# First level products of a recurrence on whole diagonal tiles, and a norm that is turned, split and multiplied block by block

## The chip, the cores and the metric

The kernel runs on one core of a Trainium2 chip. The metric is the device time of one execution in microseconds. Five engines run their own in-order programs and meet at semaphores: PE (TensorE: matmuls, and their weight loads, PEld), DVE (VectorE), ACT (ScalarE), POOL (GpSimd) and SP (SyncE, which issues most transfers). PE has two clocks, 1.2 and 2.4 GHz; a granted clock of 0.5 in a row is the lower one, 1.0 the higher.

## The reference, cut to what matters

The inputs are 512 tokens of width 1024 and a context of 256 tokens. Block 1 ends in a mixture of experts, block 2 (two layers) follows. Of block 1, this is what the change touches:

```python
h_lat = modulate(layer_norm(x), sh1, sc1)      # layer_norm(x) * (1 + sc1) + sh1
h_ctx = modulate(layer_norm(ctx), mc[0], mc[1])
q_l, k_l, v_l, rw_l = jnp.split(h_lat @ w_in, ATT_CUTS, axis=-1)
...
def wkv7_scan(r, decay, k, v, a, b, s0, reverse, return_y):
    def step(s, inp):
        rt, wt, kt, vt, at, bt = inp
        sa = jnp.einsum('bhvk,bhk->bhv', s, at)
        s = s * wt[:, :, None, :] + sa[..., None] * bt[:, :, None, :] + vt[..., None] * kt[:, :, None, :]
        y = jnp.einsum('bhvk,bhk->bhv', s, rt) if return_y else None
        return s, y
    s_fin, ys = lax.scan(step, s0, xs, reverse=reverse)
```

The scan runs over the tokens in two directions d, with 8 heads, context first and latent tokens after.

## The kernel before, in words

**Stages.** The program is a list of stages (`stage`), each with one function per engine; a stage with a fence waits for the last work of the stage ahead, one with `fence=False` waits only where a `past(...)` says so. `products` (near L300) is the usual stage: PE works off groups of matmuls into eight banks, ACT or DVE reads each bank. For precise products each operand is split into a rounded half hi (ACT, L292) and a rest lo (DVE, L295), and `three` makes hi·hi, hi·lo and lo·hi. SP streams the weights through a ring of four slots; a slot is loaded again when its user has named "freed".

**The norm.** x is normalized with tokens on partitions (`xn`). Stage h_T (L636) turns it on PE, 32 transposes for the latent tokens and 16 for the context, and one more for small columns (L336); ACT (L603) and DVE (L605) read the banks in turn with shift and scale into `hT`. Stage w_in (L668 to L712) then splits all of `hT` (`split_h`, eight pieces, alternately latent and context), then the first weight units, and multiplies. Its first group waits for the last piece (`groups[0]["after"]`). Units 0 and 1 are 256 columns of queries each with 4 groups (4 token tiles, 24 matmuls each); unit 2 is keys and values and the first that needs the context.

**The recurrence.** The 768 tokens are six chunks of 128. For each chunk and direction, `step(n)` (L1477) inverts eight heads' triangular 128x128 matrices (`Am`, the product of a chunk with itself) by doubling: 16 pairs g of head and direction. A level i joins neighbouring solved blocks: `level_p(i, d)` multiplies the part of `Am` which level i joins by the solved block's transpose (`XTp`), `level_x(i, d)` multiplies that by the solved block (`Xp`), and the result is added to `Xp`. Levels 1 to 4 work inside the four diagonal 32x32 blocks of each matrix (b), levels above in the pairs of blocks and the whole. Chain of one level, in order: `level_p` on PE (L1524), copy of the bank to `P1s` on ACT (L1712), `level_x` on PE (L1535), sum and transpose on DVE (L1826, L1813), next level. The weights of `level_p` are `Al`: the diagonal blocks of `Am`, packed to 128 x 8 x 32 (`Am32`, by ACT at L1700 and DVE at L1800), times a mask for the level, made by POOL (L1937), eight times in a step.

Beside the chain PE makes the grams (L1512, read and masked by DVE as `gm`, L1806), and in its gaps the decay of the next chunk (`in_pe`, `cum_pe`); ACT and DVE make the next chunk's exponentials and keys. The order on each engine is written out by hand in `step_pe`, `step_act`, `step_dve` and `step_pool`. `lower(d)` and `upper(d)` are banks; `quad(b)` is a quarter of the partitions. `of32` views a bank's first 256 columns as eight blocks of 32.

Of the kernel before, what the change touches and what calls it, by code (L numbers as in the profile page):

```python
# [18 lines left out]
ALU = mybir.AluOpType  # L19
# [116 lines left out]
def build(nc, a, out, known, final, upto, debug):  # L136
# [3 lines left out]
    with ctx:  # L140
# [69 lines left out]
        def program(l_):  # L210
# [419 lines left out]
            def cols_read(l, bank):  # L630
# [55 lines left out]
            groups[0]["after"] = [("w_in_h", "lo", 7)]  # L686
# [25 lines left out]
            products("w_in", groups, units=units, before=split_h)  # L712
# [396 lines left out]
            def part_three():  # L1109
# [35 lines left out]
                Al = high.take(4, 16, 32)  # L1145
# [15 lines left out]
                W_ = shaped(Al.rearrange("p a b c -> p (a b c)")[:, 0:2 * 4 * P], (2, 4, P))  # L1161
# [13 lines left out]
                packed_x = lambda d: Xp[:, 8 * d:8 * d + 8, :]  # L1175
                lm = lambda d, i: levm[:, d, i, :].unsqueeze(1).to_broadcast([P, 8, 32])
# [209 lines left out]
                def open_pool(l):  # L1386
                    l.did(G.memset(XTf, 0.0).then_inc(l.sem, 1))
# [80 lines left out]
                LEVELS = (1, 2, 3, 4)  # L1468
# [8 lines left out]
                def step(n):  # L1477
# [4 lines left out]
                    def step_pe(l):  # L1482
# [33 lines left out]
                        def level_p(i, d):  # L1516

                            l.wait_ge(*past(co, "Al", i, d))
# [83 lines left out]
                        level_p(1, 0)  # L1602
                        gram(1)
                        level_p(1, 1)
# [87 lines left out]
                    def step_act(l):  # L1692
# [10 lines left out]

                        def whole(d):
# [5 lines left out]
                        def p1(i, d):  # L1710
                            l.wait_ge(*past(co, "P1_made", i, d))
                            l.did(S.activation(packed(P1s, d), of32(lower(d)), ACT.Copy).then_inc(l.sem, 1), co, "P1", i, d)  # L1712
# [27 lines left out]
                        pack(0)  # L1740
                        pack(1)
                        whole(0)
                        p1(1, 0)
                        whole(1)
                        p1(1, 1)
                        p1(2, 0)
                        p1(2, 1)
# [7 lines left out]
                        p1(3, 0)  # L1755
                        p1(3, 1)
# [4 lines left out]
                        p1(4, 0)  # L1761
                        p1(4, 1)
# [6 lines left out]
                        p1(5, 0)  # L1769
                        p1(5, 1)  # L1770
# [14 lines left out]
                        if more:  # L1785
                            exps_act(l, n + 1, 1)
                            keys(0)
                            keys(1)
                        for d in range(2):
# [6 lines left out]
                    def step_dve(l):  # L1796
# [26 lines left out]

                        def add(i, d):
# [20 lines left out]
                        gm(0, 0)  # L1845
                        gm(0, 1)
                        add(1, 0)
                        gm(1, 0)
                        add(1, 1)
                        gm(1, 1)  # L1850
                        add(2, 0)
                        if more:
                            w_dve(l, n + 1, 0)
                        add(2, 1)
                        gm(2, 0)
                        gm(2, 1)
                        if not more:
# [3 lines left out]
                        add(3, 0)  # L1861
                        if more:
                            plus_dve(l, n + 1, 0)
                        add(3, 1)
                        gm(3, 0)
                        gm(3, 1)
                        if more:
# [1868 lines left out]
```

## Time and profile before

| | us |
|---|---|
| median of 3 runs | 3533.66 (3531.85 to 3539.24) |
| profiled execution | 3547.03 |
| its span | 3545.2 |
| w_in's first product starts | 62.18 |
| six steps of the recurrence, first to last `Am32` | 391.95 to 740.67 |

The times of the rows come from the one profiled execution, microseconds from the start of its span. A matmul in f32 has two records, and "x64" counts records. Where a row has "idle before", the engine did nothing for that time, and the arrow names what ended it; "issue" is time in which the engine waited for nothing that the profile shows.

### The profile page before, as it was taken

How to read it: one execution, taken by the hardware profiler on the slowest of the kernel's cores; microseconds unless marked ns; L12 is line 12 of the kernel's file. 1: busy time of each engine (PE TensorE's matmuls, PEld its weight loads, DVE VectorE, ACT ScalarE, POOL GpSimd, SP SyncE). 2: the span in 40 equal slices, each digit the busy share in tenths (PEclk: the TensorE clock that was granted, in tenths of full speed). 3: DMA queues.
4: the chain of work that ended last, by engine and by line, in shares of the span. 5: the costliest groups of instructions: out<-in, count | busy, mean ns of one | idle time of the engine just before them, and what ended most of it. 6: DMA issues, size and time to landing. Idle time of an engine off the chain costs nothing.

```text
span 3545.2 us, 61398 instructions
## 1 busy us (share of the span) xinstructions
PE 3214.5 (91%) x26760; PEld 2565.7 (72%) x26760; DVE 1925.4 (54%) x2832; ACT 1255.5 (35%) x2068; POOL 171.8 (5%) x167
## 2 busy tenths in 40 slices
PE   6998788889798887699999799999999999899999
PEld 4866677775443333699888568998899887579997
DVE  3356665555321112788342748873887344658863
ACT  3226433331100000454232655443543333654432
POOL 0003221230100000000000000000000000000000
PEclk8989888899899999899999999999999999899999
DMA  6240000014599997232241012323232331013322
GB/s 229 72 143 22 2 3 3 3 35 179 222 383 421 421 421 322 85 108 93 104 148 66 13 60 72 108 96 131 72 108 96 131 113 60 1 60 94 104 94 83
DMA packets 174022, 441.53 MB, mean 125 GB/s; under 512 B 5954, under 2 KB 97852, under 8 KB 149180
## 3 DMA queue, kind: packets, MB, share of 16 engines
q1 hardware_dynamic: 173756, 437.61, 33.4%
q8 instruction: 213, 3.49, 0.4%
q14 instruction: 53, 0.43, 0.0%
HBM read 435.49 MB, written 2.10 MB: 123 GB/s over the span
## 4 chain that ended last, share of the span: by engine, by line
PE 68%; DVE 9%; DMA 7%; ACT 3%; issue 3%; SPq 0%; DVEq 0%; ACTq 0%
PE banks L338 8%; PE banks L3137 7%; PE banks L3140 7%; PE banks L3139 7%; PE banks L2309 6%; PE banks L3258 4%; PE banks L3259 4%; PE banks L3257 4%; DMA ring<-in_exp_w_gate 3%; DMA ring<-in_exp_w_up 2%; PE banks L1512 1%; PE banks L380 1%; DMA ring<-in_exp_w_down 1%; PE banks L334 1%; PE banks L1535 1%
## 5 line engine op out<-in xcount | busy, mean ns | idle before, releaser
L2309 PE MATMUL banks<-ring,arena 128*64 128x512 f32 x1120 | 265.7, 617 | 43.3 <-DMA ring<-in_exp_w_gate 19.5
L3259 PE MATMUL banks<-tail_r,hid_r 128*128 128x512 f32 x704 | 279.7, 397 | 0.0
L3258 PE MATMUL banks<-ring_r,two_r 128*128 128x512 f32 x640 | 254.0, 397 | 0.0
L3257 PE MATMUL banks<-tail_r,two_r 128*128 128x512 f32 x640 | 250.7, 392 | 0.0
L2309 PEld LDWEIGHTS banks<-ring,arena 128*64 128x64 f32 x1120 | 91.5, 142 | 204.3 <-issue 186.0
L3137 PE MATMUL banks<-ring_r,tail_r 128*128 128x256 f32 x624 | 175.6, 281 | 9.0 <-DVE arena L3222 9.0
L295 DVE TENSOR_TENSOR hid_r<-arena,two_r 128x1024 fp32r<-128x1024 f32 x40 | 49.0, 1226 | 238.1 <-ACT two_r L292 223.8
L3139 PE MATMUL banks<-ring_r,tail_r 128*128 128x256 f32 x624 | 175.9, 282 | 0.0
L3137 PE MATMUL banks<-mix_r,tail_r 128*128 128x256 f32 x624 | 175.5, 281 | 0.0
L3139 PE MATMUL banks<-h_r,tail_r 128*128 128x256 f32 x624 | 174.7, 280 | 0.0
L3140 PE MATMUL banks<-mix_r,ring_r 128*128 128x256 f32 x608 | 171.2, 282 | 0.0
L3140 PE MATMUL banks<-ring_r 128*128 128x256 f32 x608 | 170.7, 281 | 0.0
L338 PE MATMUL banks<-mix_r,ring_r 128*128 128x512 f32 x400 | 157.2, 393 | 0.0
L3259 PEld LDWEIGHTS banks<-tail_r,hid_r 128*128 128x128 f32 x704 | 132.2, 188 | 29.4
L292 ACT ACTIVATE two_r<-arena 128x1024 fp32r<-128x1024 f32 x40 | 42.4, 1060 | 284.6 <-PE banks L3259 258.1
L3012 ACT ACTIVATE tail_r<-ring 128x1024 fp32r<-128x1024 f32 x80 | 84.9, 1062 | 164.2 <-PE banks L3140 152.9
L3258 PEld LDWEIGHTS banks<-ring_r,two_r 128*128 128x128 f32 x640 | 120.1, 188 | 29.7
L3257 PEld LDWEIGHTS banks<-tail_r,two_r 128*128 128x128 f32 x640 | 120.7, 189 | 28.8
L295 DVE TENSOR_TENSOR ring_r<-ring,tail_r 128x2048 fp32r<-128x2048 f32 x48 | 110.0, 2292 | 29.4 <-ACT tail_r L292 29.4
L3137 PEld LDWEIGHTS banks<-ring_r,tail_r 128*128 128x128 f32 x624 | 117.7, 189 | 10.4 <-DVE arena L3222 10.4
L2309 PE MATMUL banks<-arena 128*64 128x512 f32 x416 | 103.8, 620 | 17.0 <-DMA arena<-in_exp_w_down 12.5
L295 DVE TENSOR_TENSOR ring_r<-ring,ffn_r 128x1024 fp32r<-128x1024 f32 (+2 forms) x42 | 70.7, 1682 | 89.3 <-ACT ffn_r L292 89.0
(546 smaller groups left out, 8842.3 us busy)
## 6 DMA issues: line engine op xcount, KB each, us to landing
ring<-in_exp_w_gate SPq DMA_DIRECT2D x31, 2048.0 KB, 17.2
ring<-in_w_ffn_gate SPq DMA_DIRECT2D x44, 1024.0 KB, 5.4
ring<-in_w_ffn_up SPq DMA_DIRECT2D x44, 1024.0 KB, 5.4
ring<-in_exp_w_down SPq DMA_DIRECT2D x20, 2048.0 KB, 17.6
ring<-in_w_ffn_down SPq DMA_DIRECT2D x20, 2048.0 KB, 7.9
ring<-in_exp_w_up SPq DMA_DIRECT2D x19, 2048.0 KB, 16.2
ring<-in_w_in SPq DMA_DIRECT2D x17, 2048.0 KB, 10.2
arena<-in_exp_w_up SPq DMA_DIRECT2D x13, 2048.0 KB, 18.7
```

The costliest lines, as they stand in the source:

```text
L292: l.did(S.activation(hi, x_, ACT.Copy).then_inc(l.sem, 1), name, "hi", v)
L295: l.did(V.tensor_tensor(lo, x_, hi, ALU.subtract).then_inc(l.sem, 1), name, "lo", v)
L334: ins = TE.matmul(m[1](bank)[:, T // 2:T], m[2], m[3][:, T // 2:T], start=m[4], stop=m[5])
L338: ins = TE.matmul(m[1](bank), m[2], m[3], start=m[4], stop=m[5])
L2309: ins = TE.matmul(banks[64 * e:64 * e + 64, b0 + hf, :], lhs(kk, e), w[:, k, hf * 512:(hf + 1) * 512], start=(kk == 0), stop=(kk == KD - 1))
L3012: l.did(S.activation(hi, x_, ACT.Copy).then_inc(l.sem, 1), sx, "hi", v, name)
L3137: TE.matmul(out_, a_hi[:, k0 + k, :], b_hi[:, k, :], start=(k == 0 and p not in FREE_BANK), stop=False, skip_group_check=True)
L3139: TE.matmul(out_, a_hi[:, k0 + k, :], b_lo[:, k, :], start=False, stop=False, skip_group_check=True)
L3140: ins = TE.matmul(out_, a_lo[:, k0 + k, :], b_hi[:, k, :], start=False, stop=(k == 3), skip_group_check=True)
L3257: TE.matmul(bank, h_hi, w_hi[:, c, ns], start=(f == 0), stop=False)
L3258: TE.matmul(bank, h_hi, w_lo[:, c, ns], start=False, stop=False)
L3259: ins = TE.matmul(bank, h_lo, w_hi[:, c, ns], start=False, stop=(f == NF - 1))
```

## The change

Norm: stage h_T no longer is a list of products but has functions of its own for PE, ACT, DVE and POOL, without a fence ahead. PE turns feature blocks k of the latent tokens, ACT writes the hi half of each straight from the bank, ACT or DVE writes the full value for the lo half, DVE subtracts, and unit 0's products follow block by block (k outer, four token tiles inner), with the context's transposes between. Unit 1 follows in the same stage. DVE makes unit 0's hi half. Six products of the identity, whose result nobody reads, stand ahead of unit 0. Stage w_in then begins at unit 2.

Recurrence: `level_p` has eight matmuls for each direction with `Abd`, a zeroed 128x128 tile per pair g in which the four diagonal blocks of `Am` stand unmasked (two by ACT, two by POOL, once in a step). The level's mask is applied when the bank is read, by DVE instead of ACT, for levels 1 to 4; level 5's read stays on ACT. `gram(1)` goes behind the second `level_p`, and the order on DVE changes.

```diff
-            products("h_T",
-                     transpose_groups(lambda i: xn[:, i, :], lambda k: hT[:, k, 0:T], NT, 0, KD,
-                                      lambda k: (modcol[:, 8 + k, 0:1], modcol[:, k, 0:1])) +
-                     transpose_groups(lambda i: xn[:, i, :], lambda k: hT[:, k, T:NALL], NTC, NT, KD,
-                                      lambda k: (modcol[:, 8 + k, 1:2], modcol[:, k, 1:2])) +
-                     [{"have": ("cols",), "by": "dve", "read": cols_read,
-                       "mms": [("t", lambda b: b[:, 0:34], rows[0:34, :], ident[0:34, 0:34])]}], pool_fn=pad_zero)
...
-            def split_h(l):
-                for i in range(4):
-                    ks = slice(2 * i, 2 * i + 2)
-                    for j, (t0, t1, hi) in enumerate(((0, T, in_mix_r(mixT_at, KD, T)), (T, NALL, ctx_hi))):
-                        split(l, "w_in_h", 2 * i + j, (hT[:, ks, t0:t1], h_lo[:, ks, t0:t1], hi[:, ks, :], None), 2 * KD)
...
-            groups[0]["after"] = [("w_in_h", "lo", 7)]
+            groups, whole = groups[8:], groups[:8]
+            groups[4]["after"] = [("h", "ctx_lo", 3)]
+            for i in range(4):
+                groups[i]["after"] = [("h", "read", 1, i)]
...
+            BY_ACT = (0, 1, 2, 5, 6)
...
+                def turn(k):
+                    if k < 4:
+                        l.wait_ge(*past("mods1", "out", k))
+                    else:
+                        l.wait_ge(*past("h", "hi", k - 4))
+                        l.wait_ge(*past("h", "full", k - 4))
+                    for t in range(NT):
+                        ins = TE.transpose(banks[:, 4 + k % 4, t * P:(t + 1) * P], xn[:, t, k * P:(k + 1) * P], ident)
+                    l.did(ins.then_inc(l.sem, 1), "h", "turned", k)
...
+                for k in range(6):
+                    turn(k)
+                l.wait_ge(*past("h", "cols_read"))
+                for t in range(NT):
+                    l.wait_ge(*past("mods1", "part", t))
+                for i in range(6):
+                    TE.matmul(banks[:, 3, 0:P], ident, ident, start=True, stop=True)
+                l.wait_ge(*past("w_in", "lo", 0))
+                for k in range(KD):
+                    l.wait_ge(*past("h", "lo", k))
+                    for t in range(NT):
+                        ins = product(0, t, k)
+                        if k == KD - 1:
+                            l.did(ins.then_inc(l.sem, 1), "h", "made", 0, t)
+                    if k < 2:
+                        turn(6 + k)
+                    elif 3 <= k < KD - 1:
+                        turn_ctx(k - 3)
+                l.name_last("w_in", "used", 0)
+                l.wait_ge(*past("w_in", "lo", 1))
+                for t in range(NT):
+                    l.wait_ge(*past("h", "read", 0, t))
+                    for k in range(KD):
+                        ins = product(1, t, k)
+                    l.did(ins.then_inc(l.sem, 1), "h", "made", 1, t)
...
+                    bank = banks[:, 4 + k % 4, :]
+                    l.wait_ge(*past("h", "turned", k))
+                    l.did(of(h_hi_of(k, 0, T), k, bank, 0).then_inc(l.sem, 1), "h", "hi", k)
+                    if k in BY_ACT:
+                        l.did(of(hT[:, k, lat], k, bank, 0).then_inc(l.sem, 1), "h", "full", k)
+                l.did(S.activation(units[1][2], units[1][0], ACT.Copy).then_inc(l.sem, 1), "w_in", "hi", 1)
+                l.wait_ge(*past("h", "ctx_turned", 3))
...
+                x_, lo, hi, n = units[0]
+                l.wait_ge(ring_full[n[0] % RING], n[1])
+                l.did(V.tensor_copy(hi, x_).then_inc(l.sem, 1), "w_in", "hi", 0)
+                w_lo(l, 0)
+                for k in range(KD):
+                    l.wait_ge(*past("h", "hi", k))
+                    if k not in BY_ACT:
+                        l.did(of(hT[:, k, lat], k, banks[:, 4 + k % 4, :], 0).then_inc(l.sem, 1), "h", "full", k)
+                    l.wait_ge(*past("h", "full", k))
+                    l.did(V.tensor_tensor(h_lo[:, k, lat], hT[:, k, lat], h_hi_of(k, 0, T), ALU.subtract).then_inc(l.sem, 1), "h", "lo", k)
...
+            stage("h_T", fence=False, pe=h_pe, act=h_act, dve=h_dve, pool=h_pool)
+            products("w_in", groups, units=units, fence=False, presplit=3)
...
-                            l.wait_ge(*past(co, "Al", i, d))
+                            if i == 1:
+                                l.wait_ge(*past(co, "Abd", d))
+                                l.wait_ge(*past(co, "Abd_high", d))
                             l.wait_ge(*past(co, "XT", i - 1, d))
                             if n and i == 1:
                                 l.wait_ge(*past(before, "sum", d))
                             for g in range(8 * d, 8 * d + 8):
-                                for b in range(4):
-                                    ins = TE.matmul(cols_of(lower(d), g)[quad(b)], Al[quad(b), i - 1, g, :], XTp[quad(b), g, :],
-                                                    start=True, stop=True, tile_position=(32 * b, 32 * b))
+                                ins = TE.matmul(cols_of(lower(d), g), Abd[:, g, :], XTp[:, g, :], start=True, stop=True)
...
                         level_p(1, 0)
+                        level_p(1, 1)
                         gram(1)
-                        level_p(1, 1)
...
+                        def diagonal(d):
+                            for b in (0, 1):
+                                l.did(S.activation(Abd[quad(b), 8 * d:8 * d + 8, quad(b)].rearrange("p (h j) n -> p h j n", h=2),
+                                                   banks[quad(b), 2 * d:2 * d + 2, :].rearrange("p h (j n) -> p h j n", j=4)[:, :, :, quad(b)],
+                                                   ACT.Copy).then_inc(l.sem, 1), co, "Abd", d)
...
+                        def p1(i, d):
+
+                            if n and i == 1:
+                                l.wait_ge(*past(before, "state", 1))
+                            l.wait_ge(*past(co, "P1_made", i, d))
+                            l.did(V.tensor_tensor(packed(P1s, d), of32(lower(d)), lm_of_turned(d, i), ALU.mult).then_inc(l.sem, 1),
+                                  co, "P1", i, d)
...
-                        for i in LEVELS:
-                            for d in range(2):
-                                l.wait_ge(*past(co, "Am32", d))
-                                l.wait_ge(*past(co, "Am32_high", d))
-                                l.did(G.tensor_tensor(Al[:, i - 1, 8 * d:8 * d + 8, :], packed(Am32, d), lm(d, i), ALU.mult)
-                                      .then_inc(l.sem, 1), co, "Al", i, d)
+                        for d in range(2):
+                            l.wait_ge(*past(co, "Am32_high", d))
+                            for b in (2, 3):
+                                l.wait_ge(*l.own())
+                                l.did(G.tensor_copy(Abd[quad(b), 8 * d:8 * d + 8, quad(b)], packed(Am32, d)[quad(b)])
+                                      .then_inc(l.sem, 1), co, "Abd_high", d)
```

## Rows read from the trace of the kernel before

**Rows 1.** The page's sections 1 and 3: busy time and share; queue packets and MB.
```profile
PE 3214.5 (91%) x26760; PEld 2565.7 (72%) x26760; DVE 1925.4 (54%) x2832; ACT 1255.5 (35%) x2068; POOL 171.8 (5%) x167
...
q8 instruction: 213, 3.49, 0.4%
```

**Rows 2.** Windows, norm and w_in: engine busy (instructions), PEclk, DMA share, GB/s.
```profile
47.50:50.50 3.00, 3.00 (x28) 2.84 (x26) 2.88 (x5) 2.41 (x5) 0.00 (x0) 1.00 1.05 386
52.00:62.00 10.00, 0.00 (x0) 0.00 (x0) 9.21 (x10) 9.18 (x10) 0.00 (x0) 0.61 0.47 164
62.00:68.00 6.00, 5.82 (x27) 5.85 (x28) 2.24 (x2) 0.32 (x1) 0.00 (x0) 0.51 0.00 0
68.00:87.00 19.00, 19.00 (x163) 19.00 (x162) 2.29 (x1) 4.17 (x8) 0.00 (x0) 1.00 0.01 2
68.00:198.00 130.00, 130.00 (x842) 117.90 (x841) 44.08 (x63) 29.07 (x50) 0.00 (x0) 1.00 0.19 65
```

**Rows 3.** Waits of PE, 42 to 200 us: total, times, longest.
```profile
PE banks L338 <- DVE ring_r L295: 11.4, 1, 11.4
```

**Rows 4.** Timeline, 42 to 70 us: start, duration, engine, line, operation, count.
```profile
42.97 7.79 PE L336 MATMUL banks<-arena 128*128 128x128 f32 x49 [0.86 <-PE banks L552]
...
45.03 0.78 ACT L603 ACTIVATE arena<-banks,arena 128x512 f32<-128x512 f32 x1 [2.16 <-PE banks L336]
...
53.93 0.68 DVE L295 TENSOR_TENSOR in_hT_r<-arena,in_r 128x512 fp32r<-128x512 f32 x1
...
59.75 4.49 DVE L295 TENSOR_TENSOR ring_r<-ring,in_r 128x2048 fp32r<-128x2048 f32 x2
```

**Rows 5.** Timeline of SP, 80 to 100 us.
```profile
87.77 0.38 SPq L229 DMA_DIRECT2D ring<-in_w_in  x1
```

**Rows 6.** Waits of PE, 389 to 801 us, the recurrence.
```profile
PE banks L1535 <- issue: 26.3, 18, 2.5
PE banks L1524 <- POOL arena L1937: 12.7, 10, 2.6
PE banks L1524 <- issue: 10.2, 9, 2.3
...
PE banks L1535 <- DVE ring L1806: 2.7, 6, 0.6
```

**Rows 7.** Timeline of PE, 595 to 604 us, step 3.
```profile
600.20 1.29 PE L1535 MATMUL banks<-arena 32*32 32x32 f32 x80 [0.29 <-DVE ring L1806]
602.54 0.86 PE L1535 MATMUL banks<-arena 32*32 32x32 f32 x48 [1.05 <-issue]
```

**Rows 8.** Windows, level part of step 3 and most of the recurrence.
```profile
592.66:638.70 46.04, 35.61 (x1372) 29.72 (x1368) 28.10 (x55) 18.93 (x50) 11.02 (x14) 0.85 0.01 4
390.00:780.00 390.00, 318.33 (x9118) 278.09 (x9120) 225.93 (x406) 132.24 (x322) 89.94 (x101) 0.89 0.04 11
```

**Rows 9.** Source line L229's instructions, 27 to 28 us: the first w_in loads.
```profile
DMA to landing us min/median/max: 13.2/15.7/18.2
```

**Rows 10.** Groups by line of PE, 389 to 801 us: busy, mean ns, idle before.
```profile
L1524 PE MATMUL banks<-arena 32*32 32x32 f32 x3072 | 41.2, 210 | 23.8 <-POOL arena L1937 12.7 <-issue 10.2 <-DVE arena L1813 0.8
```

**Rows 11.** Timeline of PE, 510 to 516 us.
```profile
511.23 3.74 PE L1669 MATMUL banks<-arena 128*128 128x64 f32 x32
```

**Rows 12.** Timeline of PE, 1021 to 1032 us.
```profile
1024.43 4.57 PE L2294 MATMUL banks<-aff_r,g_r 128*128 128x4 f32 x32
```

**Rows 13.** Timeline of PE, 868 to 880 us.
```profile
872.16 3.60 PE L2053 MATMUL banks<-arena 128*128 128x16 f32 x16 [4.49 <-ACT arena L2103]
```

**Rows 14.** Windows around a fall of the clock.
```profile
1023.60:1027.07 3.47, 3.47 (x33) 3.43 (x31) 1.29 (x2) 0.78 (x1) 0.00 (x0) 1.00 1.01 427
1027.07:1030.50 3.43, 3.43 (x18) 3.35 (x17) 1.15 (x5) 0.00 (x0) 0.00 (x0) 0.50 1.02 425
```

**Rows 15.** Source lines L1712 and L1826: ns min/median/max, first and last start.
```profile
L1712 ACT ACTIVATE arena<-banks x60: 383/383/384, 396.6 to 778.4; 128x256 f32<-128x256 f32 x60
...
L1826 DVE TENSOR_TENSOR arena<-banks,arena x48: 384/424/426, 400.7 to 774.7; 128x256 f32<-128x256 f32 x48
```

More of the change, by code:

```diff
@@ new lines, in h_pe, with turn_ctx, product @@
+            def h_pe(l):
+                l.wait_ge(*smalls["cols"])
+                l.wait_ge(*past("end", "norm1", "dve"))
+                l.did(TE.transpose(banks[:, 0, 0:34], rows[0:34, :], ident[0:34, 0:34]).then_inc(l.sem, 1), "h", "cols")
+                def turn(k):
[7 more added lines that the diff above has]
+                    l.did(ins.then_inc(l.sem, 1), "h", "turned", k)
+                def turn_ctx(c):
+                    l.wait_ge(*past("h", "hi", 4 + c))
+                    l.wait_ge(*past("h", "full", 4 + c))
+                    for j in range(2):
+                        for t in range(NTC):
+                            ins = TE.transpose(banks[:, 4 + c, (2 * j + t) * P:(2 * j + t + 1) * P],
+                                               xn[:, NT + t, (2 * c + j) * P:(2 * c + j + 1) * P], ident)
+                    l.did(ins.then_inc(l.sem, 1), "h", "ctx_turned", c)
+                def product(u, t, k):
+                    _, lo, hi, _ = units[u]
+                    x_hi, x_lo = h_parts(k, t * P, (t + 1) * P)
+                    bank = banks[:, t, 0:256]
+                    TE.matmul(bank, x_hi, hi[:, k, :], start=(k == 0), stop=False)
+                    TE.matmul(bank, x_hi, lo[:, k, :], start=False, stop=False)
+                    return TE.matmul(bank, x_lo, hi[:, k, :], start=False, stop=(k == KD - 1))
+                for k in range(6):
[23 more added lines that the diff above has]
+                    l.did(ins.then_inc(l.sem, 1), "h", "made", 1, t)
+                l.name_last("w_in", "used", 1)
+                l.name_last("freed", units[1][3][0])
@@ new lines, in h_act, with of, read @@
+            def h_act(l):
+                def of(dst, k, v, at_):
+                    return S.activation(dst, v, ACT.Identity, bias=modcol[:, k, at_:at_ + 1], scale=modcol[:, 8 + k, at_:at_ + 1])
+                def read(u, t):
+                    l.wait_ge(*past("h", "made", u, t))
+                    whole[4 * u + t]["read"](l, banks[:, t, :])
+                    l.name_last("h", "read", u, t)
+                l.wait_ge(*l.own())
[7 more added lines that the diff above has]
+                l.wait_ge(*past("h", "ctx_turned", 3))
+                for t in range(NT):
+                    read(0, t)
+                split(l, "w_in", 2, units[2], 2)
+                for c in range(4):
+                    for j in range(2):
+                        k = 2 * c + j
+                        l.did(of(h_hi_of(k, T, NALL), k, banks[:, 4 + c, 256 * j:256 * j + 256], 1).then_inc(l.sem, 1), "h", "ctx_hi", c)
+                for t in range(NT):
+                    read(1, t)
@@ new lines, in h_dve, with of @@
+            def h_dve(l):
+                def of(dst, k, v, at_):
+                    return V.tensor_scalar(dst, v, modcol[:, 8 + k, at_:at_ + 1], modcol[:, k, at_:at_ + 1], ALU.mult, ALU.add)
+                l.wait_ge(*past("h", "cols"))
+                cols_read(l, banks[:, 0, :])
+                l.name_last("h", "cols_read")
+                x_, lo, hi, n = units[0]
+                l.wait_ge(ring_full[n[0] % RING], n[1])
+                l.did(V.tensor_copy(hi, x_).then_inc(l.sem, 1), "w_in", "hi", 0)
+                w_lo(l, 0)
+                for k in range(KD):
+                    l.wait_ge(*past("h", "hi", k))
[3 more added lines that the diff above has]
+                    l.did(V.tensor_tensor(h_lo[:, k, lat], hT[:, k, lat], h_hi_of(k, 0, T), ALU.subtract).then_inc(l.sem, 1), "h", "lo", k)
+                w_lo(l, 1)
+                l.wait_ge(*past("end", "h_T", "pool"))
+                split(l, "w_in", 2, units[2], 2)
+                for c in range(4):
+                    l.wait_ge(*past("h", "ctx_hi", c))
+                    for j in range(2):
+                        k = 2 * c + j
+                        l.did(of(hT[:, k, ctxs], k, banks[:, 4 + c, 256 * j:256 * j + 256], 1).then_inc(l.sem, 1))
+                    l.wait_ge(*l.own())
+                    ks = slice(2 * c, 2 * c + 2)
+                    l.did(V.tensor_tensor(h_lo[:, ks, ctxs], hT[:, ks, ctxs], ctx_hi[:, ks, :], ALU.subtract).then_inc(l.sem, 1), "h", "ctx_lo", c)
@@ L714, in program, with h_pool @@
+            def h_pool(l):
+                for e in ("pe", "act"):
+                    l.wait_ge(*past("end", "mods1", e))
+                pad_zero(l)
+            stage("h_T", fence=False, pe=h_pe, act=h_act, dve=h_dve, pool=h_pool)
+            products("w_in", groups, units=units, fence=False, presplit=3)
             pass
@@ L1144, in part_three @@
                 XTf = high.take(16, P)
-                Al = high.take(4, 16, 32)
+                Abd = high.take(16, P)
+                W_ = region(high.at, 2, 4, P)
                 Xp = high.take(16, 32)
@@ L1386, in open_pool @@
                 def open_pool(l):
+                    l.did(G.memset(Abd, 0.0).then_inc(l.sem, 1))
                     l.did(G.memset(XTf, 0.0).then_inc(l.sem, 1))
```

46 lines of the change are left out of this document (27 added, 19 removed).

## The prediction

> **What bounds the kernel now.** I read the page first: TensorE (PE) is busy for 91 % of the span [rows 1]. So a change pays where PE idles, where PE runs at the lower of its two clocks, or where PE has more to do than it needs. The change touches two places, and I read each by itself.
>
> First the norm ahead of w_in. The windows show PE without one instruction from 52 to 62 us, then 27 products in six microseconds at granted clock 0.51, then full clock and 100 % busy up to 198 us [rows 2]. The waits put the hole at 11.4 us, all in front of the first w_in product [rows 3]. The timeline shows what stands in it: the 49 transposes, then the hi and lo halves of h in turn on ScalarE (ACT) and VectorE (DVE), and last two lo halves of weights, 4.49 us for two [rows 4]. PE has no gap for 130 us behind it, so whatever unit 1 of w_in gains stays gained: unit 1's end is the moment at which SyncE may issue the next w_in transfer, 87.77 us [rows 5].
>
> Second the recurrence, six steps. The waits of PE from 389 to 801 us have 26.3 us in front of L1535 (`level_x`) and 10.2 us in front of L1524 (`level_p`) that end with "issue", so no semaphore explains them; 12.7 us in front of L1524 that end with POOL's L1937 (the masked `Al`); and 2.7 us on DVE's L1806 [rows 6]. The "issue" gaps stand behind trains of small matmuls: 1.05 us after 80 records of 32x32 tiles [rows 7]. I read them as the supply of instructions, since the instruction queue moved 213 packets for 61398 instructions [rows 1]; that is an inference. The clock there is not full: 0.89 over 390 to 780 us, 0.85 over the level part of step 3 [rows 8].
>
> **Part B, the norm.** Removed: the hole and its 27 slow products. The new order: PE turns the small columns and feature blocks 0 to 5 (25 transposes) from about 42.2 us, where L552 lets go. At the lower clock a transpose takes (7.79 - 28 x 0.107)/21 = 0.23 us, with 0.107 = 3.00/28 at full clock [rows 2, 4]; 25 of them are 5.6 us, to 47.8. The six extra 128x128 products (two records each) add 12 x 0.11 = 1.3, to 49.1. DVE meanwhile reads the columns (0.7), copies the hi half of weight tile 0 and makes its lo half. Its 2048-column copy is not in the trace: 1.1 us (half) to 2.3 (all) of the 2.25 us that the subtraction of that size took [rows 4]. I take 1.7, nearer to neither, as it is one operand for two: lo of the weights is done near 47.3, and block 0's lo (0.68, [rows 4]) near 48.0. PE is later by 1.1 us; at the upper bound by 0.5. The weights landed at 27.3 + 13.2 = 40.5 [rows 9], and nothing waits for them.
>
> From 49.1 unit 0 has 96 products at 19.00/163 = 0.117 us [rows 2], 11.2, with 24 transposes between them, 24 x 0.11 = 2.7: 63.0. ACT has 13 reads of 0.78 before that (10.1 us from 43.4) and is ahead of block 7; DVE has eight lo at 0.68 and three full at about 0.8, 7.9 us, less than the 13.9 that PE takes. Unit 1 is another 11.2: 74.2. Before, the same 192 products ended at 62.18 + 5.82 + 165 x 0.117 = 87.3, which SyncE's 87.77 [rows 5] puts at 87.5 or so. Unit 2's split and the context's halves lie beside unit 1; if that cover went, they would cost a few microseconds once. From 87.5 to 74.2 is -13.3. SyncE's later loads hang on "freed" by PE and come earlier with it; POOL's `pad_zero` (0.33 us) is beside. Bounds: -10 if the first products run at the lower clock again (27 x (0.216 - 0.117) = 2.7), -14 if the copy is at its lower bound and the clock rises early.
>
> Whether it does, rows tell: from 47.5 to 50.5 us, with transposes alone on PE, the granted clock was 1.00 [rows 2]. The Trainium skill, "TensorE: Matmul & The Clock Gate", Part 4 (PE-mode transpose), says that a transpose does not count as PE work for the clock and that full clock does not engage in it. By that rule the first products would stay slow and part B be worth -10.6; the trace disagrees here, and the sum goes by the row.
>
> **Part A, the recurrence.** Each of 48 `level_p` had 32 matmuls of 32x32 tiles (64 records); it gets eight with the whole 128x128 diagonal tile as weights and 32 columns (16 records). Before, the 48 took 41.2 us together, 0.86 each, mean over both clocks [rows 10]. The trace has no whole-tile matmul of 32 columns, but the neighbours on both sides agree: 64 columns, 32 records in 3.74 us at full clock [rows 11]; 4 columns, 32 in 4.57, part of it at half [rows 12]. Pitch is (3.74 - 0.17)/32 = 0.112, so 16 records last 1.96 us at full clock; 16 records of 16 columns at half clock lasted 3.60 [rows 13]. At full clock: 48 x 1.96 - 41.2 = +52.9. The bound below is 0 (they might overlap as the small tiles do), above +132 (all at 3.60).
>
> Clock. From 1023.60 to 1027.07 PE was busy for 3.47 of 3.47 us, at granted clock 1.00, mostly with whole-tile matmuls of 4 columns; in the next stretch the clock was 0.50 [rows 14]. So being busy does not keep the level; PE full of matmuls with few columns lost it. With 64 columns the pitch stayed that of full clock [rows 11]. 32 columns lie between, two `level_p` stand behind each other (3.6 us), and grams and `level_x` of more work stand between the pairs. I take half of the 48 at half clock: 24 x (3.60 - 1.96) = +39.4; ends 0 and +78.7.
>
> Removed: the "issue" gaps, 26.3 + 10.2 = 36.5. A level has 64 records fewer of each `level_p`'s kind in two halves (128 to 32 for the pair), and each that is left lasts longer than a small one, so supply keeps up. The DVE wait of 2.7 goes, since `level_p` lasts longer than it. Of POOL's 12.7 I count half, 6.4: instead of one masked product POOL makes two copies of 32 partitions for each direction before the first `level_p`, and those are no shorter together. Sum -45.6, ends -15 and -52. The mask moves to DVE's read of the bank, 0.42 us, where ACT's plain read took 0.38 [rows 15]; both stand between `level_p` and `level_x`: 48 x 0.04 = +2. On DVE eight such reads per step (3.4 us) are queued ahead of `gm` and `add`, which have slack, as DVE is busy for 28.1 of 46.0 us in the level part [rows 8]. `kd` ahead of `gm(4,0)` delays gram 5 by at most one 0.8 us operation per step (0 to +5; I take 0). The moved gram 1, `W_`'s new place and the memset of `Abd` lie beside other work: 0.
>
> Recurrence: +52.9 + 39.4 + 2 - 45.6 = +48.7. With part B: +48.7 - 13.3 = +35.4. The profiled execution took 3547.03 us, 13.4 above the median 3533.66; from the former I get 3582.4, and on the median 3569.
>
> **Rivals.**
> 1. The clock holds, and the kernel gets faster. Place: the six level parts. The falls of before may come from the idle gaps there (clock 0.85 with PE busy 35.6 of 46.0 us, [rows 8]); if the gaps go, the clock rises. Then part A is +52.9 + 2 - 45.6 = +9.3, and the lower clock gives back a third of 0.15 x 46 us per step, 2.3 x 6 = 14: -4.7. Sum -18.0, about 3516. It decides at 11 of the 48: with fewer than 11 `level_p` at half clock (11 x 1.64 = 18) the change pays. Against it stands the fall in the middle of full work [rows 14]. The Trainium skill, same page, "Why this matters for your kernels", advises to leave no idle gaps between bursts of matmuls so that the rate does not drop; by that advice this is what happens.
> 2. New falls replace old ones: a quarter of the 48 at half clock (+19.7) and the 14 us given back. -13.3 + 9.3 + 19.7 - 14 = +1.7, 3535. For it: the level part is at the lower clock for 30 % of its time already.
> 3. The change doesn't do what it says: the supply gaps stay, as L1535's trains of small tiles are untouched. +36.5 more: 3606. Against it: the trains between fetches get shorter.
> 4. Part B brings nothing, DVE or ACT being the late one (say the copy far above its bound): +35.4 + 13.3 = +48.7, 3582.
>
> **How the numbers follow.** Forecast 0.44, rival 1 0.28, rival 2 0.14, rival 3 0.08, rival 4 0.06. The forecast's own range, with a quarter to three quarters of the 48 at half clock (19.7 either way), is 3549 to 3589. The range over all reaches down into rival 1: 3512 to 3588; outside stay rival 3 and the outer tails. About 0.2 % (7 us) is what a measurement of this kernel can tell from no change. Faster by more: rival 1 and a little of rival 2, 0.30. Within: most of rival 2, 0.11. Slower: the rest, 0.59.
>
> **What would show it.** Right: the first w_in product near 49 us and unit 1's end near 74; `level_p` at 1.8 to 2.0 us or 3.6; PEclk in the level part below 0.85; hardly any "issue" in front of L1535. Wrong: `level_p` under 1.5 us; PEclk above 0.9 in the level part (rival 1); issue waits as before (rival 3); a wait of PE on DVE in front of unit 0 (rival 4).

## The result

The changed kernel takes 3567.03 us (median of 6 runs, 3550.55 to 3591.45); before, 3535.59 in the same comparison (3531.49 to 3543.48). The ratio is 1.0078, 95 % interval 1.0055 to 1.0102: slower by some 28 us. The profiled execution of the changed kernel took 3577.09 us, that of before 3547.03: +30.1.

**The whole.** Of the page's sections 1 to 3: busy time with share and instructions, the granted clock in 40 slices, the instruction queue.

```profile
PE 3300.5 (92%) x24468; PEld 2653.9 (74%) x24468; DVE 1945.4 (54%) x2888; ACT 1248.2 (35%) x2048; POOL 147.2 (4%) x144
...
PEclk9999878789799999799999899999999999899999
...
q8 instruction: 195, 3.19, 0.4%
```

PE is busy for 86 us more on 2292 records fewer, and the instruction queue moves 195 packets where it moved 213 [rows 1]: less to fetch, longer to do.

**The norm.** Timeline of PE in the changed kernel, 36 to 45 us (start, duration, engine, line, operation, records):

```profile
36.65 1.95 PE L552 MATMUL banks<-arena 128*128 128x2 f32 x16
...
38.70 3.43 PE L723 MATMUL banks<-arena 128*128 128x128 f32 x20
...
43.27 1.57 PE L748 MATMUL banks<-arena 128*128 128x128 f32 x12
44.59 0.36 PE L739 MATMUL banks<-in_r,mix_r 128*128 128x256 f32 x1
```

SP's next w_in transfer, from SP's timeline of the same kernel, answers to [rows 5]:

```profile
70.33 0.38 SPq L229 DMA_DIRECT2D ring<-in_w_in  x1
```

The transposes (L723) follow the modulation's last products (L552), the six extra products (L748) come next, and the first w_in product starts at 44.59 instead of 62.18; what it stood behind is in [rows 4]. Its 11.4 us wait [rows 3] has no successor. The end of unit 1 moved from 87.77 to 70.33, 17.4 us.

Not all of the 17.4 is the change's. In before, the modulation's last products stood later and took longer:

```profile
38.53 3.58 PE L552 MATMUL banks<-arena 128*128 128x2 f32 x16
```

They ended at 42.11 there and at 38.60 in the changed kernel: 3.5 us that lie ahead of the change. Counted from that end, the next w_in transfer came 45.7 us later in before and 31.7 in the changed kernel: -13.9.

**The recurrence.** Windows from the first `Am32` copy to the last product of the recurrence's states, here of before (span, then busy us and records of PE, PEld, DVE, ACT, POOL, then PEclk, DMA share, GB/s):

```profile
391.95:805.80 413.85, 341.26 (x9341) 299.59 (x9342) 239.03 (x426) 139.32 (x334) 100.72 (x110) 0.89 0.03 10
```

The same window of the changed kernel:

```profile
367.97:829.90 461.93, 430.50 (x7037) 390.95 (x7038) 257.49 (x473) 131.75 (x310) 74.41 (x86) 0.82 0.03 8
```

461.9 against 413.9: +48.1. PE's busy time went from 341.3 to 430.5 (+89.2), its idle time from 72.6 to 31.4 (-41.2), and the clock from 0.89 to 0.82. Groups of PE by line over the same stretch (busy, mean ns, idle before and its releaser):

```profile
L1644 PE MATMUL banks<-arena 128*128 128x32 f32 x768 | 110.9, 308 | 12.1 <-ACT arena L1825 9.7 <-DVE arena L1933 1.6 <-ACT arena L1832 0.7
...
L1654 PE MATMUL banks<-arena 32*32 32x32 f32 x3072 | 40.8, 220 | 0.0
L1345 PE MATMUL banks<-ring,arena 128*128 128x128 f32 x160 | 26.9, 335 | 0.0
```

The decay's products, which are L1345 here, are L1226 in before:

```profile
L1226 PE MATMUL banks<-ring,arena 128*128 128x128 f32 x160 | 20.8, 280 | 5.2 <-DVE arena L1265 4.0 <-issue 1.2
```

`level_p` (L1644) has 110.9 us where it had 41.2 [rows 10]: +69.7. The other 19.5 of the 89.2 are work that the change does not touch, at the lower clock: the decay's products take 26.9 where they took 20.8, the grams 76.1 where they took 70.8. `level_x` (L1654) as a whole did not change: 40.8 against 40.7. And the waits that answer to [rows 6] (engine, line, waited for, total, times, longest):

```profile
PE banks L1644 <- ACT arena L1825: 9.7, 6, 2.7
PE banks L1631 <- DVE ring L1926: 8.1, 5, 1.6
...
PE banks L1644 <- DVE arena L1933: 1.6, 3, 0.7
```

No "issue" is left among them. In place of POOL's 12.7 us stand 9.7 put down to ACT and 1.6 on DVE, and a wait of the grams (L1631) for DVE's `Gm` that was 1.1 us before is 8.1.

Step 3 shows the clock's place. Timeline of PE in the changed kernel:

```profile
597.00 1.94 PE L1644 MATMUL banks<-arena 128*128 128x32 f32 x16 [1.73 <-ACT arena L1825]
599.58 3.42 PE L1644 MATMUL banks<-arena 128*128 128x32 f32 x16 [0.64 <-DVE arena L1933]
...
604.95 1.86 PE L1654 MATMUL banks<-arena 32*32 32x32 f32 x128
...
607.83 3.76 PE L1644 MATMUL banks<-arena 128*128 128x32 f32 x32
```

Windows of the level part of this step, of the stretch behind its second `level_p`, and of the next pair:

```profile
593.50:640.00 46.50, 42.23 (x900) 37.46 (x896) 28.24 (x58) 12.88 (x35) 6.54 (x10) 0.79 0.01 3
602.94:607.83 4.89, 4.89 (x148) 3.90 (x147) 2.75 (x6) 0.00 (x0) 0.00 (x0) 0.63 0.01 3
607.83:611.50 3.67, 3.67 (x34) 3.65 (x32) 1.02 (x2) 1.14 (x4) 0.00 (x0) 1.00 0.02 4
```

The first `level_p` has full clock (1.94 us at a granted 1.00), the second is nearly all at half (3.42 at 0.53), and the grams and `level_x` behind it run at a granted 0.63 though PE is busy for 4.89 of 4.89 us; the next pair is at full clock again. So a fall that `level_p` brings on is paid in part by what stands behind it.

### The profile page after: what moved, and what is told of

Its sections match the earlier page's. It is cut to its first block, busy times and chain, and to the rows that moved or that the text cites. A ratio compares the mean times of both kernels' runs of the same rounds, so it can differ in the third digit from the quotient of the medians.

```text
span 3575.3 us, 56780 instructions
## 1 busy us (share of the span) xinstructions
PE 3300.5 (92%) x24468; PEld 2653.9 (74%) x24468; DVE 1945.4 (54%) x2888; ACT 1248.2 (35%) x2048; POOL 147.2 (4%) x144
## 3 DMA queue, kind: packets, MB, share of 16 engines
q1 hardware_dynamic: 173756, 437.61, 32.8%
## 4 chain that ended last, share of the span: by engine, by line
PE 70%; DVE 8%; DMA 7%; ACT 3%; issue 2%; SPq 0%; DVEq 0%; ACTq 0%
PE banks L338 8%; PE banks L3274 7%; PE banks L3277 7%; PE banks L3276 7%; PE banks L2446 6%; PE banks L3395 4%; PE banks L3396 4%; PE banks L3394 4%; DMA ring<-in_exp_w_gate 3%; PE banks L1644 3%; DMA ring<-in_exp_w_up 2%; PE banks L1631 2%; PE banks L380 1%; PE banks L334 1%; PE banks L1345 1%
## 5 line engine op out<-in xcount | busy, mean ns | idle before, releaser
L1644 PEld LDWEIGHTS banks<-arena 128*128 128x128 f32 x768 | 108.6, 228 | 19.1 <-ACT arena L1825 12.0
L1644 PE MATMUL banks<-arena 128*128 128x32 f32 x768 | 110.9, 308 | 12.1 <-ACT arena L1825 9.7
```

Source lines behind the costliest of these rows:

```text
L1644: ins = TE.matmul(cols_of(lower(d), g), Abd[:, g, :], XTp[:, g, :], start=True, stop=True)
```

## The experiments

Each kernel was timed in turns with the kernel before, whose median drifted between the comparisons (3535 to 3548), so the ratios count. In the expectations T is the theory throughout, and R (or a rival with a number) what speaks against it. The theory: the norm's part gains, the recurrence's part loses more, and it loses because whole-tile matmuls of 32 columns last longer and keep PE busy with too little work for the upper clock.

**The two parts by themselves.** e1 has the hunks from the recurrence's memory on, e2 those of the norm.

> The recurrence's part of the change alone, on the norm of before. Theory T (the recurrence pays with PE time and the lower clock, the norm gains by itself, and the two add): slower than before by what the two profiles show between the first pack and the end of the recurrence, 461.9 - 413.9 = 48 us, so about 3584 (3570 to 3600). Rival R (the loss comes from the earlier start, which puts the same work under the lower clock at other places, and the recurrence's edit itself costs little): under 3560.

> The norm's part alone, on the recurrence of before. T: faster by what the profiles show up to the first pack of the recurrence, 391.95 - 367.97 = 24 us, of which 17.4 by the next w_in transfer (87.77 to 70.33): 3512 (3505 to 3520). R: the 6.5 us behind the w_in transfer were chance, so 3518, and what it gains is given back in the recurrence by other falls of the clock: 3525 to 3540.

Measured: e1 3581.21 us, ratio 1.0116 (1.0085 to 1.0146), +41 us. e2 3527.60, ratio 0.9957 (0.9938 to 0.9976), -15 us. Together +26, and both in one kernel gave +28: within the intervals they add, and R falls for e1. For e2 the size of T was too large; the median of 3527.60 lies where R's second half had it, but before ran 8 us above its earlier median here. Window of the recurrence in e1:

```profile
381.90:841.20 459.30, 427.18 (x7037) 387.70 (x7038) 257.03 (x474) 131.63 (x310) 74.32 (x86) 0.82 0.03 8
```

And in e2:

```profile
368.50:779.90 411.40, 334.95 (x9341) 295.97 (x9342) 239.97 (x425) 139.34 (x334) 101.27 (x110) 0.91 0.03 10
```

With the old norm the recurrence takes 459.3 us at 0.82, with the old recurrence 411.4 at 0.91: all of the loss stands there and is e1's. How far a window of one execution can be trusted, e6 and e10 below show. They have the old recurrence too (e10 with two operations of DVE swapped); here are their windows:

```profile
371.20:788.50 417.30, 344.89 (x9341) 302.75 (x9342) 239.21 (x426) 139.31 (x334) 101.04 (x110) 0.88 0.03 10
376.80:795.80 419.00, 344.69 (x9341) 304.80 (x9342) 239.86 (x425) 139.46 (x334) 101.25 (x110) 0.89 0.03 10
```

So the old recurrence lies between 411.4 and 419.0 us, at a clock of 0.88 to 0.91, and a difference of a few microseconds between two windows shows nothing.

But e1, with the norm as it was, reaches the recurrence at 381.90, and before at 391.95. Ten microseconds up to that point come without any change to the norm, so the profile's 24 us there were not all the norm's. That the 6.5 us behind the w_in transfer were chance (R's first half) is what the times fit; that the gain was given back in the recurrence is not seen. Of the norm itself all traces say the same: from the modulation's last product to the next w_in transfer the two kernels with the old norm take 45.7 (before) and 45.0 us (e1), the ten with the new one and its extra products 31.2 to 32.4.

**Four times the columns, same instructions.** e3 changes the one line of `level_p`:

```diff
-                                ins = TE.matmul(cols_of(lower(d), g), Abd[:, g, :], XTp[:, g, :], start=True, stop=True)
+                                c = min(4, 8 - g % 8)
+                                ins = TE.matmul(lower(d)[:, (g % 8) * 32:(g % 8 + c) * 32].rearrange("p (c n) -> p c n", n=32),
+                                                Abd[:, g, :], XTp[:, g:g + c, :], start=True, stop=True)
```

> The changed kernel, but each of level_p's matmuls takes up to four neighbouring blocks of XTp as moving columns (128 columns for the first five of eight, then 96, 64, 32) and the next ones overwrite the extra columns: as many instructions, at full clock the same pitch, more columns. T (the clock falls because whole-tile matmuls of 32 columns keep PE busy with little work): PEclk in the recurrence rises from 0.82 to 0.88 or more, level_p comes to 48 x 1.96 = 94 us or a little over instead of 111, the rest of PE gives back some 20 us: 30 us faster than the changed kernel, near 3537 (3525 to 3550). R (the loss is only the length of the whole-tile matmuls, and the clock falls by itself): 3565 or slower, PEclk 0.82.

Measured: 3523.56 us, ratio 0.9949 (0.9929 to 0.9970). The window of its recurrence:

```profile
368.80:775.50 406.70, 366.95 (x7037) 335.74 (x7038) 255.28 (x473) 131.62 (x310) 74.35 (x86) 0.98 0.03 10
```

The group of `level_p` in e3, by line:

```profile
L1645 PE MATMUL banks<-arena 128*128 128x128 f32 (+3 forms) x768 | 90.2, 275 | 14.0 <-ACT arena L1827 9.6 <-DVE arena L1935 2.9 <-ACT arena L1834 1.4
```

PEclk is 0.98, the recurrence 406.7 us instead of 461.9, `level_p` 90.2 instead of 110.9, with as many records and more idle time of PE than in the changed kernel (406.7 - 367.0 = 39.7 against 31.4). In step 3 the second `level_p` now takes 1.94 us as the first does, where it took 3.42. More columns, nothing else, turn the loss of 28 us into a gain of 18. T holds, with a gain above what it said (46 us, not 30); R, that the length alone is the loss, falls. This version beats both kernels.

The Trainium skill, "TensorE: Matmul & The Clock Gate", "Why this matters for your kernels", advises to leave no long idle gaps between bursts of matmuls, or the rate drops. Idle time does not order these two kernels: the one with less of it (31.4 us against 39.7) has the lower clock (0.82 against 0.98). Rival 1 of the prediction had carried the advice over to the short gaps of [rows 6].

**Twice the columns.** e7 is e3 with `min(2, ...)`.

> The changed kernel with level_p's moving columns doubled (64 for seven of eight) in place of four times. T: 64 columns held full clock in the rows of before, so PEclk in the recurrence is near the 0.98 of four times: 3520 to 3535. Rival R5 (the gain grows with the columns without a step): half way between the changed kernel and four times, PEclk 0.90, about 3545.

Measured: 3542.63 us, ratio 0.9988 (0.9973 to 1.0003). Its window:

```profile
370.00:803.10 433.10, 399.95 (x7037) 364.79 (x7038) 254.81 (x473) 131.60 (x310) 74.37 (x86) 0.89 0.03 9
```

PEclk 0.89 and 433.1 us, between the changed kernel and e3. Here T's number was wrong and R5's right. A stretch of nothing but 64-column products had full clock in before [rows 11], but between grams, small tiles and waits 64 did not hold it here.

**Small tiles again.** e4 puts 32 matmuls of 32x32 tiles back into `level_p`, with `Abd[quad(b), g, quad(b)]` as weights.

> The changed kernel, but level_p as 32 matmuls of 32x32 tiles again, now on the diagonal blocks of Abd; the mask stays on DVE's read, the four copies of the blocks stay. T: level_p back from 111 to about 41 us, but the waits of PE that end with issue come back (36 us in before) and PEclk is 0.88 or more: near the norm alone, 3505 to 3520. R (what costs is the new order, the mask on DVE and the copies of the blocks, not the whole tiles): 3535 or slower.

Measured: 3537.90 us, ratio 0.9972 (0.9953 to 0.9992). Its window:

```profile
374.50:791.70 417.20, 343.68 (x9341) 301.60 (x9342) 253.65 (x473) 131.73 (x310) 74.08 (x86) 0.88 0.03 10
```

Waits of PE in that window:

```profile
PE banks L1656 <- issue: 18.3, 15, 2.4
...
PE banks L1645 <- issue: 8.2, 9, 1.4
PE banks L1631 <- DVE ring L1928: 8.1, 14, 1.1
```

The clock is back at 0.88, the recurrence at 417.2 us, and the "issue" waits are back too (18.3 + 8.2). The time came out above T's range and inside R's, but the kernel before ran 8 us above its earlier median in this comparison; against e2 the intervals overlap. The windows decide: of the 48 us some 45 hang on the whole tiles (461.9 to 417.2), and 417.2 lies within the spread of the old recurrence (411.4 to 419.0), so no loss by the new order and the copies is shown.

**Columns in small tiles.** e5 is e2 with the same widening of the old `level_p`.

> The norm's part alone, and in the recurrence of before the 32x32 tile matmuls of level_p take up to four neighbouring blocks of XTp as moving columns, the extra ones being overwritten. Theory T (columns keep the clock, whatever the tile): PEclk in the recurrence rises from 0.91 to 0.95 or more; PE waits for its next instructions there anyway (27.7 + 7.0 us), so the longer matmuls cost little: 3510 to 3525, at or below the norm alone. Rival R3 (the clock follows the share of the array that works, not the columns, so a 32x32 tile gains next to nothing from more columns, and a tile of four times the columns lasts longer): PEclk 0.91 or less, level_p from 41 to 80 us or more, 3540 or slower.

Measured: 3527.85 us, ratio 0.9959 (0.9944 to 0.9974). Its window:

```profile
368.00:783.40 415.40, 358.42 (x9341) 322.75 (x9342) 239.49 (x425) 139.27 (x335) 101.80 (x110) 0.98 0.03 10
```

Its `level_p`, by line:

```profile
L1643 PE MATMUL banks<-arena 32*32 32x128 f32 (+3 forms) x3072 | 79.2, 251 | 16.5 <-POOL arena L2057 9.0 <-issue 7.0
```

PEclk 0.98: columns hold the clock in small tiles as well, which R3 denied. But `level_p` takes 79.2 us, about twice its 41, as R3 said, since a small tile of four times the columns lasts longer. The two cancel, and the time is e2's: neither T's 3510 to 3525 nor R3's 3540.

**Columns where they are not free.** e8 is e3 with `level_x` widened in the same way.

> As the kernel with four times the columns in level_p, and level_x's tile matmuls widened in the same way too. T: the clock is at 0.98 already, so there is little left to win, and level_x gets longer where its records follow each other without a gap: 0 to 25 us slower than four times in level_p alone, 3525 to 3545. Rival (a 32x32 tile matmul costs the same with more columns, and the last lower stretches go): 3515 to 3522.

Measured: 3546.63 us, ratio 1.0007 (0.9993 to 1.0020). Its window:

```profile
371.20:810.30 439.10, 410.46 (x7037) 382.09 (x7038) 260.20 (x473) 131.66 (x310) 75.12 (x86) 0.97 0.03 9
```

Its `level_x`, by line:

```profile
L1657 PE MATMUL banks<-arena 32*32 32x128 f32 (+3 forms) x3072 | 73.5, 249 | 0.0
```

`level_x` takes 73.5 us, 32.8 in e3, the recurrence 439.1 with the clock at 0.97: a full clock alone is not worth having. T's direction; 20 us slower than e3 by the ratios, while the windows are 32 us apart; the profiled execution (3563.58 us) was the slowest of its 12.

**A filler.** e11 is e2 with one extra product at the head of each second `level_p` and `level_x`, as here:

```diff
+                            if d == 1:
+                                TE.matmul(lower(d)[:, 256:512], ident, masks[:, 0, :], start=True, stop=True)
                             for g in range(8 * d, 8 * d + 8):
```

> The norm's part alone, and in the recurrence one product of 256 columns with the identity (into columns that nobody reads) at the head of each second level_p and each second level_x, 48 in all. T (columns hold the clock wherever they come from): PEclk in the recurrence up from 0.91 to 0.94 or more; they cost 48 x 0.24 = 11 us of PE, part of it in gaps, and give back 5 to 15: 3520 to 3530. Rival (the clock follows gaps, not columns): PEclk 0.91 and 8 to 11 us slower than the norm alone, 3535 to 3540.

Measured: 3526.88 us, ratio 0.9941 (0.9921 to 0.9962). The window:

```profile
376.70:790.50 413.80, 358.25 (x9437) 300.78 (x9438) 239.10 (x425) 139.47 (x334) 100.76 (x110) 0.95 0.03 10
```

PEclk 0.95, above the 0.88 to 0.91 of the old recurrence: columns that nobody reads raise the clock too. 413.8 us lie within its 411.4 to 419.0, so what they give back they cost. The slower time that the rival named did not come. But the fillers also cut PE's idle time (55.6 us against e2's 76.5), so this run alone does not rule out that gaps decide; the changed kernel and e3 do, where the clock rises from 0.82 to 0.98 with more idle time.

**Without the extra products.** e6 is e2 without the six products of the identity.

> The norm's part alone without the six products of the identity ahead of unit 0. T: they stand at full clock and wait for nothing, so their 1.3 us are a plain cost as long as DVE's lo halves are early: 1 us faster or the same as the norm alone, 3526 to 3528. R4 (they hold the clock over the first products): the first 27 products at the lower clock, 2.7 us slower, about 3530. Both are below what the times can tell; the trace decides, by the granted clock from the first product on.

Measured: 3529.96 us, ratio 0.9966 (0.9953 to 0.9980), no difference from e2 in time. Timeline of PE up to the first w_in product:

```profile
42.15 5.29 PE L723 MATMUL banks<-arena 128*128 128x128 f32 x24
47.18 0.37 PE L739 MATMUL banks<-in_r,mix_r 128*128 128x256 f32 x1
```

Windows ahead of it and behind it:

```profile
42.15:47.18 5.03, 5.03 (x25) 5.03 (x25) 4.82 (x7) 4.40 (x10) 1.21 (x8) 0.50 1.05 387
47.21:60.00 12.79, 12.79 (x111) 12.79 (x110) 8.75 (x11) 6.77 (x9) 0.00 (x0) 1.00 0.77 275
```

Transposes alone at half clock, then full clock from the first product on, without the extra products: R4 is not borne out in this execution. From the modulation's last product to the next w_in transfer e6 takes 30.9 us, where e8 to e11, whose modulation ended at the lower clock as well, take 32.0 to 32.4 with the extra products: they are the plain cost that T named, too small for the times. The Trainium skill, "TensorE: Matmul & The Clock Gate", Part 4 (PE-mode transpose), says that transposes do not count as PE work and that full clock does not engage in them. The clock rose at 47.2 behind five microseconds of nothing else, as it had at 47.4 in before, where it stayed up in the transposes [rows 2]. For these f32 transposes the trace disagrees.

**The wait that was covered.** e9 is e3, e10 is e2, both with one swap on DVE (`gm(4, 1)` masks the second half of gram 4, for which gram 5 on PE waits; `add(4, 0)` adds the result of level 4 of one direction):

```diff
                         gm(4, 0)
-                        add(4, 0)
                         gm(4, 1)
+                        add(4, 0)
                         add(4, 1)
```

> The kernel with four times the columns in level_p, and on DVE gm(4,1) ahead of add(4,0). T: the wait of PE for DVE's Gm in front of the gram, 6.7 us there, is new in the changed order because the gap that ended with issue used to cover it; it goes, and nothing waits for add(4,0) before gram 5 is through: 5 to 8 us faster than four times alone, 3515 to 3520. Rival R6 (the wait only moves to pair_p, which needs the sum of level 4): no difference, 3522 to 3526.

> The same swap on the norm alone, with the recurrence of before. T: there PE waits at that place for instructions, not for DVE, so the swap gives nothing: 3525 to 3530, like the norm alone. R6': 5 us or more faster would mean that the gap was DVE's all along.

Measured: e9 3530.69 us, ratio 0.9934 (0.9906 to 0.9963); e10 3530.86, 0.9943 (0.9924 to 0.9963). Neither is told from e3 or e2 in time. Window of e9:

```profile
371.30:774.30 403.00, 364.79 (x7037) 334.67 (x7038) 256.11 (x473) 131.78 (x310) 74.30 (x86) 0.99 0.03 10
```

Its wait at the grams:

```profile
PE banks L1631 <- DVE ring L1928: 3.3, 4, 0.8
```

And what PE waits for in front of `level_x` in e10:

```profile
PE banks L1653 <- issue: 27.0, 18, 2.7
```

In e9 the wait falls from 6.7 to 3.3 us, half of what T said. But other waits grew: those in front of a later product, L1693 (`whole_p`), from 1.7 to 6.6 us, 2.9 of them on DVE, so a part of the wait may only have moved, as R6 had it, though to another place. The recurrence's 403.0 against 406.7 is within the spread of single windows, and no gain is shown. In e10 the "issue" wait is as long as in e2 (27.0, 27.7) and nothing is won, as T said.

## Why the prediction was right, and where it was not

The forecast was slower, 3569 us; measured 3567.03. That the two lie 2 us apart is luck: against the kernel before it was +35.4 us forecast, and the ratio gives +28 (19 to 36). The two large terms came out close: recurrence +48.7 forecast, +48.1 in the profile and +41 (30 to 52) in e1; norm -13.3 forecast, -13.9 in the profile (behind the modulation) and -15 (-22 to -8) in e2. The direction and its cause, the clock under whole-tile products of 32 columns, are what e3 and e4 show. Under the recurrence's term steps were off by some 20 us that cancelled.

1. `level_p` at full clock, 1.96 us: the rows show 1.94; at half 3.42 where I took 3.60. The neighbours of 64 and of 16 columns gave the cost of 32.
2. Half of the 48 at half clock was too many. 110.9/48 = 2.31 on average is (2.31 - 1.94)/(3.42 - 1.94) = a quarter. The term for `level_p` was forecast at +92.3 and is +69.7. The clock's cost was there, but lay elsewhere: 19.5 us more for grams, the decay's products and other work behind, which I had put at nothing. The step that failed is the clock's term, +39.4, which charges all of the lower clock to `level_p`: about 17 of it is there (69.7 - 52.9), and 19.5 behind.
3. The "issue" waits: 36.5 forecast to go, and they are gone. They belong to the trains of small tiles, as e4 brings 26.5 of them back; that it is the supply of instructions stays my inference. (Each `level_p` has 48 records fewer, 64 to 16, not 64 as I wrote.)
4. POOL's 12.7: I let half go. Nearly nothing went: 12.0 us stand there under other names. In step 3, `level_p` starts at 597.00 and DVE's first transposed block ends at 596.21 + 0.45 = 596.66, as DVE's timeline has it, while the copies that it needs had ended at 595.07 (ACT) and 595.90 (POOL); the row's label ACT is the copy for the other direction. So in this step the path was DVE's chain and not the copies.
5. The gram behind level 4: I took 0 of 0 to 5 for the order on DVE. The wait grew by 7.0 us (1.1 to 8.1). Not `kd` was the cause, which stands where it stood in before. I read it as the "issue" gap of `level_x` having covered `gm(4, 1)`: the swap halves the wait in e9, and in e10, where the gap is still there, nothing is won.
6. In the norm I had PE begin at 42.2 us, behind the modulation, and the first product at 49.1. PE does begin there, but in the profiled execution the modulation had ended at 38.6, and the first product came at 44.59. Where it ended late, as in e9 (at 41.8), the first product stands at 48.40 and the next transfer at 74.14, near my 49.1 and 74.2. DVE's copy of the weights took 1.23 us, near its lower bound, where I had 1.7; it began at 40.25 because it waited 0.96 us for the weights to land, where I had nothing wait for them. PE was the later all the same.

Of the signs that the prediction named, `level_p` (1.94 and 3.42 us), the clock in the level part (0.79, below 0.85) and the missing "issue" came; the first product at 49 did not in this execution.

Rival 1 was wrong for the change as it is, and close in number for what lay beside it: in e3 the clock holds and `level_p` is still long. The forecast for it was 3516 and -0.5 %; e3 measured -0.51 %. But its reason, that the clock rises because the gaps go, is not what happened: in e3 it rose by more columns, with more idle time. Rival 2 had the count right, a quarter at half clock, and the rest wrong: the 14 us were not given back. Rival 3 falls with the waits, rival 4 with the first product at 44.59, in front of which PE does not wait for DVE. The decision point of rival 1, 11 of 48 at half clock, was counted with `level_p` alone; with about 12 of 48 the change already loses 28 us, because of what the clock costs behind.

## What to carry to other kernels

A PE that is kept busy is not thereby a PE at full clock: here PE was busy for 430.5 of 461.9 us at a clock of 0.82 with products of 32 columns, and as many instructions with 64 and up to 128 columns had 0.89 and 0.98. Where instructions have room (the pitch is the same at 32 and at 128 columns with whole tiles), stream more columns and overwrite the extra ones: one line gave back 46 us here; where more columns make the matmul longer (small tiles), it gives nothing. And before counting a wait as won, look which other chain ends within the same microsecond, and what a gap that goes away had covered.

## What the runs showed of the hardware that was not expected

- Whole-tile f32 matmuls of 32 to 128 columns cost the same at full clock: 16 records of 32 columns took 1.94 us in the changed kernel, and 16 of four mixed widths took 1.94 in e3.
- 32x32 tiles of up to 128 columns take about twice as long as those of 32 (`level_p` 79.2 us in e5 against 41.2 in before, `level_x` 73.5 in e8 against 32.8 in e3).
- PE was 93 % busy in the recurrence both of the changed kernel, with `level_p` of 32 columns, and of e8, with `level_p` and `level_x` of up to 128; the granted clock was 0.82 in the one and 0.97 in the other.
- The changed kernel's six runs lie within 41 us (3550.55 to 3591.45) and e1's within 33, e3's seven within 18. That falls of the clock at different places from run to run make this spread is not shown; the twenty runs of before beside e3 lie within 26 us.
